# A two-layer decoder trunk in float32 split pairs: 512-column U products, halves added in PSUM, and another order of TensorE's round

## The diff under test

The low parts of U slots 8 and later, which VectorE makes during the decoding, are placed at other points of it, and TensorE computes one more leading pair before the decoding's own matmuls. For pairs 17 to 63, xh and xl lie side by side in one tile, and the high part of U multiplies both in one matmul of 512 columns; the low part of U adds its 256 columns onto the first half. The two halves of a bank are then added (ScalarE copies the second half to SBUF, VectorE adds), and gelu, the multiplication with the gates and the sources of the split stay in PSUM banks 4 and 5. Each such pair takes both banks. TensorE's round becomes weighted(p), spread_wide, hidden_wide(p + 2), and hidden_wide waits for the whole weighing of the pair before it.

```diff
+AFTER = {1: EARLY + 3, 4: EARLY + 4, 7: EARLY + 5, 10: EARLY + 6, 13: EARLY + 7}
-        xh = sb("xh", [P, DC, SEQ], F32R)
-        xl = sb("xl", [P, DC, SEQ], F32R)
+        xx = sb("xx", [P, DC, 2, SEQ], F32R)
+        xh, xl = xx[:, :, 0, :], xx[:, :, 1, :]
...
+        def summed(j):
+            return psum[:, 4:6, j * SEQ:(j + 1) * SEQ]
...
+                def hidden_wide(i, p):
+                    w = [a.rearrange("p (e k n) -> p e k n", e=2, k=DC) for a in parts(L, u_slot(p))]
+                    if isinstance(i, int) and (2 * i + p) % QP == 1:
+                        pe.wait_ge(gelu_ok, L * PAIRS + 2 * i + p)
+                    else:
+                        pe.wait_ge(w_ok, L * PAIRS + 2 * i + p)
+                    for e in range(2):
+                        half(L, u_slot(p), e, i)
+                        for k in range(DC):
+                            pe.matmul(bank(4 + e, 512), w[0][:, e, k, :], xx[:, k, :, :].rearrange("p a t -> p (a t)"),
+                                      start=(k == 0), stop=False, skip_group_check=True)
+                            ins = pe.matmul(bank(4 + e, SEQ), w[1][:, e, k, :], xh[:, k, :], start=False, stop=(k == DC - 1),
+                                            skip_group_check=True)
+                    ins.then_inc(slot_used, 1)
...
-                for p in range(1, EARLY + 1):
+                for p in range(1, EARLY + 2):
                     hidden(0, p)
...
-                hidden(0, EARLY + 1)
+                hidden(0, EARLY + 2)
                 pe.wait_ge(rout_dve, L + 1)
                 for n in range(NB):
                     spread(q0 + n, n % 2, n)
-                    if n % 2 and n > 1:
-                        hidden(0, EARLY + 1 + n // 2)
+                    if n in AFTER:
+                        hidden(0, AFTER[n])
+                hidden(0, QP)
...
+                hidden_wide(0, LEAD)
+                def rounds(quarter, i):
+                    for k in range(2):
+                        p = quarter * QP + k
+                        weighted(i, p)
+                        if quarter < QUARTERS - 1:
+                            spread_wide(q0 + (quarter + 1) * NB + 2 * i + k, k)
+                        hidden_wide(i, p + 2)
...
-                            hidden(i, p + 1)
-                            weighted(i, p)
-                            if quarter < QUARTERS - 1:
-                                spread_wide(q0 + (quarter + 1) * NB + 2 * i + k, k)
...
+                def gelu_wide(i, p):
+                    used(act, L, u_slot(p) + 4 * i)
+                    g = GL[:, p % 2, :].rearrange("p (e t) -> p e t", e=2)
+                    act.activation(g, summed(1), ACT.Copy).then_inc(hc_ok, 1)
+                    if not isinstance(i, int) or p < PAIRS - 1:
+                        high_half(L, u_slot(p + 1), i, 0)
+                    act.wait_ge(hs_ok, L * (PAIRS - QP - 1) + 2 * i + p - QP)
+                    to = g if isinstance(i, int) and (2 * i + p) % QP == 0 else summed(0)
+                    act.activation(to, summed(0), ACT.Gelu).then_inc(gelu_ok, 1)
+                    if not isinstance(i, int) or p < PAIRS - 1:
+                        high_half(L, u_slot(p + 1), i, 1)
...
+                        gelu_wide(i, p + 1)
+                        high_half(L, v_slot(p + 1), i, 0)
+                        if quarter < QUARTERS - 1:
+                            gates_out(quarter + 1, i, k)
+                        high_half(L, v_slot(p + 1), i, 1)
...
                 dve.tensor_tensor(c16, c16, last(gden[:, 0, :, :], TOPK), ALU.subtract).then_inc(ge_in, 1)
+                low_lead(EARLY)
...
+                low_lead(EARLY + 1)
                 n2 = T * PH * TOPK // 2
...
-                low_lead(EARLY)
...
-                low_lead(EARLY + 1)
...
                                   last(gden[:, 1, :, :], TOPK), ALU.mult).then_inc(rout_ok, 1)
+                low_lead(EARLY + 2)
...
+                def weigh_wide(i, p):
...
+                    dve.tensor_tensor(summed(0), summed(0), g, ALU.mult).then_inc(w1_ok, 1)
...
+                    dve.tensor_copy(hi_, summed(0)).then_inc(w2_ok, 1)
+                    dve.wait_ge(w2_ok, n + 1)
+                    dve.tensor_tensor(lo_, summed(0), hi_.bitcast(F32), ALU.subtract).then_inc(w_ok, 1)
...
+                def halves_added(i, p):
+                    n = L * (PAIRS - QP - 1) + 2 * i + p - QP
+                    dve.wait_ge(hc_ok, n)
+                    dve.tensor_tensor(summed(0), summed(0), GL[:, p % 2, :].rearrange("p (e t) -> p e t", e=2),
+                                      ALU.add).then_inc(hs_ok, 1)
...
                 for n in range(NB):
                     onehots(0, 0, n, first=(L == 0 and n < 2))
-                    if n % 2 and n < NB - 1:
-                        low_lead(EARLY + 2 + n // 2)
+                    if n in AFTER:
+                        low_lead(AFTER[n])
+                    elif n == NB - 2:
+                        low_lead(QP)
...
                             low(i, quarter * QP + k)
                             ahead(quarter, i, k)
-                            weigh(i, quarter * QP + k + 1)
+                            halves_added(i, quarter * QP + k + 1)
+                            weigh_wide(i, quarter * QP + k + 1)
                             pieces_added(quarter + 1, i, k)
```

More of the change, by code:

```diff
@@ L89 @@
 EARLY = 8
-assert NB == QP
+AFTER = {1: EARLY + 3, 4: EARLY + 4, 7: EARLY + 5, 10: EARLY + 6, 13: EARLY + 7}
+assert NB == QP and max(AFTER.values()) == QP - 1
 M_NORM = 0
@@ L337, in trunk @@
         b_ok, e_ok, a_ok, g_ps, g_ok = (sem(n) for n in ("b_ok", "e_ok", "a_ok", "g_ps", "g_ok"))
-        gm_ok = sem("gm_ok")
+        gm_ok, hc_ok, hs_ok = sem("gm_ok"), sem("hc_ok"), sem("hs_ok")
         gelu_ok, w_ok, acc_ps = sem("gelu_ok"), sem("w_ok"), sem("acc_ps")
@@ L844, in _ @@
                         spread(q0 + NB + 4 * i + k, k % 2)
-                for quarter in range(1, QUARTERS):
-                    with pe.Fori(0, QP // 2 - (quarter == QUARTERS - 1)) as i:
-                        for k in range(2):
-                            p = quarter * QP + k
-                            hidden(i, p + 1)
-                            weighted(i, p)
-                            if quarter < QUARTERS - 1:
-                                spread_wide(q0 + (quarter + 1) * NB + 2 * i + k, k)
-                hidden(0, PAIRS - 1)
+                hidden_wide(0, LEAD)
[6 more added lines that the diff above has]
+                        hidden_wide(i, p + 2)
+                for quarter in range(1, QUARTERS):
+                    with pe.Fori(0, QP // 2 - 1) as i:
+                        rounds(quarter, i)
+                    if quarter < QUARTERS - 1:
+                        rounds(quarter, QP // 2 - 1)
                 weighted(0, PAIRS - 2)
@@ L862, in _ @@
                 pe.wait_ge(pl_ok, L + 1)
-                pe.wait_ge(gelu_ok, PAIRS * (L + 1))
+                pe.wait_ge(w_ok, PAIRS * (L + 1))
                 half(L, S_PLEP, 0)
@@ L1108, in gelu @@
                     used(act, L, u_slot(p) + 4 * i)
[L1109 to L1114, removed]
+                    out_ = lead_slot(step * i + p) if p < QP else GL[:, p % 2, :]
                     src = bank(4 + p % 2, 512)
@@ L1136, in _ @@
                 act.activation(c16, c16, ACT.Exp).then_inc(ge_ok, 1)
-                lead(0, range(EARLY - 1, EARLY + 2))
+                lead(0, range(EARLY - 1, EARLY + 3))
                 act.wait_ge(rout_dve, L + 1)
@@ L1140, in _ @@
                     gates_out(0, 0, n)
-                    if n % 2 and 1 < n < NB - 1:
-                        lead(0, (EARLY + 1 + n // 2,))
+                    if n in AFTER:
+                        lead(0, (AFTER[n],))
                 gelu(0, QP)
@@ L1159, in _ @@
                     act.wait_ge(w_ok, L * PAIRS + quarter * QP)
[L1160 to L1168, removed]
+                    with act.Fori(0, QP // 2 - 1) as i:
+                        rounds(quarter, i)
+                    if quarter < QUARTERS - 1:
+                        rounds(quarter, QP // 2 - 1)
+                gelu_wide(0, PAIRS - 1)
                 high(L, v_slot(PAIRS - 1))
@@ L1666, in onehots @@
                     ins.then_inc(a_ok, 1)
+                def weigh_wide(i, p):
+                    n = L * PAIRS + 2 * i + p
+                    g = ar(p // QP % 2 * SEQ * QI, SEQ * QI)[:, bass.ds((2 * i + p % QP) * 512, 512)]
+                    g, hi_, lo_ = (v.rearrange("p (e t) -> p e t", e=2) if len(v.shape) == 2 else v
+                                   for v in (g, Wh[:, p % 2], Wl[:, p % 2]))
+                    dve.wait_ge(gelu_ok, n + 1)
+                    dve.tensor_tensor(summed(0), summed(0), g, ALU.mult).then_inc(w1_ok, 1)
+                    dve.wait_ge(w1_ok, n + 1)
+                    if isinstance(i, int):
+                        used(dve, L, v_slot(2 * i + p - 2))
+                    else:
```

(11 more changed lines are left out.)

## The computation

```python
def peer_ffn(x, w_q, sub_keys, u, v):
    q = (x @ w_q).reshape(b, s, PEER_HEADS, 2, PEER_DQ // 2)
    sc = jnp.einsum('bshcd,hcnd->bshcn', q, sub_keys)
    s1, i1 = lax.top_k(sc[..., 0, :], 16)
    s2, i2 = lax.top_k(sc[..., 1, :], 16)
    ...
    top_s, pos = lax.top_k(cand, 16)
    eidx = jnp.take_along_axis(cidx, pos, axis=-1)
    gate = jax.nn.softmax(top_s, axis=-1)
    ...
    hid = jax.nn.gelu(jnp.einsum('btd,bthkd->bthk', xb, u[eb]), approximate=False)
    w = (gb * hid)
    return jnp.einsum('bthk,bthkd->btd', w, v[eb])
```

## Baseline

| what | value |
|---|---|
| time, median of 3 runs | 2157.45 us (2156.95 to 2162.39) |
| time of the profiled execution | 2157.94 us |
| span of the profile | 2156.2 us |
| busy: PE, DVE, ACT, POOL | 96%, 76%, 44%, 40% |
| chain that ended last, by engine | PE 86%, DVE 5%, ACT 3%, issue 2%, POOL 2% |
| PE busy in 496 to 680 us, with the granted clock | 184.00 of 184.00 us, clock 1.00 |
| PE busy in 863 to 1046 us | 182.96 of 183.00 us, clock 1.00 |
| DVE busy in 496 to 680 / in 863 to 1046 us | 169.84 / 117.24 us |
| PE busy and granted clock in 300 to 310 us | 3.89 of 10.00 us, 0.90 |
| the same in 310 to 320 us | 9.93 of 10.00 us, 0.76 |
| the same in 330 to 340 us | 5.46 of 10.00 us, 0.60 |
| DVE L1689 (cast of a weighed pair to its high part), mean of 128 | 1660 ns |
| DVE L1691 (its low part), mean of 128 | 2057 ns |

### Its profile

One profiled execution on the slowest core, in us unless ns is written; L12 is line 12 of the kernel. 1 busy time (PEld: TensorE's weight loads), 2 busy tenths in 40 slices (PEclk: granted clock), 3 DMA queues, 4 the chain that ended last, 5 costly groups with the idle time before them and its releaser, 6 DMA issues.

```text
span 2156.2 us, 44566 instructions
## 1 busy us (share of the span) xinstructions
PE 2075.4 (96%) x16954; PEld 1894.2 (88%) x16974; DVE 1639.1 (76%) x2759; ACT 954.3 (44%) x1423; POOL 854.1 (40%) x360
## 2 busy tenths in 40 slices
PE   6989988999999999999989899899999999999998
PEld 6979988888999898999888799898798989989997
DVE  4563798998998999667354628989989989987773
ACT  5564443334444444434555544343344444444344
POOL 4534640003444444444555267200044344443444
PEclk9999999999999999999999999899999999999999
DMA  6403442444555445555444044334455544544553
GB/s 239 153 26 138 159 155 100 157 164 168 183 179 181 176 175 177 185 183 195 156 159 155 1 157 157 137 116 159 156 176 175 177 179 179 185 175 177 193 186 107
DMA packets 48521, 342.59 MB, mean 159 GB/s; under 512 B 5536, under 2 KB 6560, under 8 KB 7200
## 3 DMA queue, kind: packets, MB, share of 16 engines
q1 hardware_dynamic: 47984, 337.94, 43.9%
q10 hardware_dynamic: 432, 3.21, 0.4%
HBM read 340.08 MB, written 1.05 MB: 158 GB/s over the span
## 4 chain that ended last, share of the span: by engine, by line
PE 86%; DVE 5%; ACT 3%; issue 2%; POOL 2%; DMA 1%; SPq 0%; DVEq 0%; ACTq 0%; POOLq 0%
PE psum L455 26%; PE psum L456 25%; PE psum L457 25%; PE psum L774 2%; PE psum L783 1%; POOL wl L375 1%; ACT wh L363 1%; DMA ring<-stream 1%; DVE wl L375 1%; PE psum L674 1%; PE psum L598 1%; PE psum L744 1%; PE psum L469 1%; PE psum L666 1%; DVE arena L1661 1%
## 5 line engine op out<-in xcount | busy, mean ns | idle before, releaser
L375 POOL TENSOR_TENSOR wl<-ring,wh 128x1024 fp32r<-128x1024 f32 x336 | 829.3, 2489 | 1241.9 <-ACT wh L363 1238.6
L363 ACT ACTIVATE wh<-ring 128x1024 fp32r<-128x1024 f32 x628 | 627.9, 1047 | 378.2 <-PE psum L457 365.3
L455 PE MATMUL psum<-xh,wh 128*128 128x256 f32 (+1 forms) x2320 | 668.9, 288 | 13.1 <-DVE wl L375 12.2
L456 PE MATMUL psum<-xl,wh 128*128 128x256 f32 (+1 forms) x2320 | 660.3, 285 | 0.0
L457 PE MATMUL psum<-xh,wl 128*128 128x256 f32 (+1 forms) x2320 | 660.3, 285 | 0.0
L455 PEld LDWEIGHTS psum<-xh,wh 128*128 128x128 f32 (+1 forms) x2320 | 447.8, 193 | 15.5 <-issue 13.8
L456 PEld LDWEIGHTS psum<-xl,wh 128*128 128x128 f32 (+1 forms) x2320 | 448.1, 193 | 1.3
L457 PEld LDWEIGHTS psum<-xh,wl 128*128 128x128 f32 (+1 forms) x2320 | 447.5, 193 | 0.2
L455 PE MATMUL psum<-wh,Wh 128*128 128x512 f32 (+1 forms) x1056 | 412.9, 391 | 4.3 <-POOL Wl L1231 2.0
L456 PE MATMUL psum<-wl,Wh 128*128 128x512 f32 (+1 forms) x1056 | 408.8, 387 | 0.0
L457 PE MATMUL psum<-wh,Wl 128*128 128x512 f32 (+1 forms) x1056 | 407.7, 386 | 0.0
(11 more groups left out here) (236 smaller groups left out, 2062.0 us busy)
## 6 DMA issues: line engine op xcount, KB each, us to landing
ring<-stream SPq DMA_DIRECT2D x318, 1024.0 KB, 4.8
arena<-keys ACTq DMA_DIRECT2D x2, 1024.0 KB, 6.6
smr<-rows SPq DMA_DIRECT2D x1, 1090.0 KB, 11.0
smr<-rows ACTq DMA_DIRECT2D x1, 1090.0 KB, 5.4
h<-x SPq DMA_DIRECT2D x1, 1024.0 KB, 5.0
out<-h SPq DMA_DIRECT2D x4, 256.0 KB, 2.1
sm<-cols SPq DMA_DIRECT2D x1, 728.0 KB, 9.1
kst<-consts SPq DMA_DIRECT2D x1, 495.5 KB, 7.7
```

What stands on the lines that cost most here:

```text
L363: nc.scalar.activation(wh[:, buffer_of(L, n), c], ring[:, (L * SLOTS + n) % RING, c], ACT.Copy).then_inc(hi_ok, 1)
L375: eng.tensor_tensor(wl[:, b, c], ring[:, (L * SLOTS + n) % RING, c], wh[:, b, c].bitcast(F32), ALU.subtract).then_inc(done, 1)
L455: pe.matmul(o, a[0], b[0], start=start, stop=False, **kw)
L456: pe.matmul(o, a[0], b[1], start=False, stop=False, **kw)
```

## A guess before measuring

The prediction took TensorE to bound the rounds and summed 2157.45 - 18 (merged matmuls) - 14 (decoding) + 3 (quarter ends) = 2128 us, range 2110 to 2152.

## On the chip

Change in run time: -0.37%.

The changed kernel takes 2148.98 us (median of 11 runs, 2143.42 to 2155.62) against 2156.95 us of the kernel before (median of 11): ratio 0.9963, 95% interval 0.9946 to 0.9979. It is faster, by 8 us where 29 were forecast: just inside the stated range of 2110 to 2152, but little more than a quarter of the gain. Its profiled execution took 2148.03 us, span 2146.2 us.

What follows compares the result with a forecast made beforehand.

Steps and rivals of the forecast that it cites:

- the decoding: Decoding in each layer: early low part and one more leading pair fill TensorE's waits, 7 us per layer, 14 in all.
- the quarter starts: Where quarters of the experts meet: one weighing stays in SBUF, for which 3 us were allowed.
- TensorE bounds the rounds: Rounds: TensorE is busy 184.00 of 184.00 us; merged matmuls save 0.0123 us 16 times per pair, 18 us over 94 pairs.
- The chain of copy, add, gelu, multiply, cast and subtract: Single-buffered chain in the rounds: 4.7 us, to fit in weighted (5.5 us) plus spread (0.6 us, none in last quarter).
- The steps with a PSUM source escape GpSimd: VectorE's chain in the rounds: steps like the 0.69 us one; cast and subtraction from SBUF took 1660 and 2057 ns.
- The rival forecast: Rounds: PSUM steps wait for GpSimd or are slow, TensorE stalls 1.5 us in 94 rounds, about 2265 us; slower: 0.14.
- The clock was to add to the gain: Decoding: the granted clock falls to 0.76 and 0.60 after TensorE's gaps of 6.1 and 4.3 us in each layer.

## Afterwards

### Why the gain was 8 us and not 29

**The main cause.** The change gives TensorE 0.2 us per round, 17.5 us in all, and takes 13 us back at four places: the second U product of each of the two middle quarters of the experts, in either layer. There TensorE waits up to 2.8 us, 10.3 us in the four, until the pair before is weighed (its gelu multiplied by the gates and split in two parts). Since the new U product fills both PSUM banks that hold such products, it can't start earlier. VectorE comes late to it: it has weighed one pair from SBUF (1.8 us), and its one-hot factors then stand behind GpSimd for 2.2 us. With the weighing put ahead of the factors on VectorE, nothing else changed, the kernel took 2135.79 us, 13 us less. The rounds of the four waits are 2.7 to 2.9 us longer than the steady 11.58, and a lower granted clock behind a wait adds to it (in layer 2 the clock was 0.86 in the 12 us around the first one, and that round took 16.14 us instead of 14.3). The rest of the shortfall is the decoding, which was to give 14 us and gave 1 to 3. Two terms of the sum were thus mis-sized: the quarter starts by 10 us, the decoding by 11 to 13.

**TensorE bounds the rounds, and three matmuls of 256 columns cost 0.0123 us more than one of 512 and one of 256 (18 us in all).** Right in mechanism: the round of a middle quarter fell from 11.78 to 11.58 us. With the weighing put first the pairs of the two layers are 8.70 and 8.79 us shorter than before, 17.5 in all, but that the total came so close is in part luck. In the last quarter only 0.11 us of 0.20 came: there the pair of a 512- and a 256-column matmul starts every 0.353 us (16 of them from 906.35 to 911.99 us) instead of every 0.347, and why is open. On the other hand the kernel before had some rounds of 11.89 to 11.98 us where quarters meet, which are gone (0.7 us more per layer).

**The chain of copy, add, gelu, multiply, cast and subtract fits, barely, in the V products of a pair plus the spread.** Right in the steady rounds: four VectorE steps of 0.69 to 0.70 us each, and TensorE waits in none of them, also in the last quarter without a spread. The window was counted from when the halves are there, though, and not from when VectorE is free.

**The steps with a PSUM source escape GpSimd.** Right. The cast and the subtraction, 1660 and 2057 ns on average before, take 0.69 us each while GpSimd runs. The Trainium skill says so too, under "SBUF — State Buffer", section "Who interferes with whom": a VectorE instruction with at most one SBUF input, outside the two-port modes, does not contend with GpSimd, and one with two SBUF inputs contends with a GpSimd instruction that reads SBUF. This case agrees on both: 0.69 us for the first kind, 2.96 us instead of 0.75 for the one-hot factors of the second. The rival forecast, in which they still wait and TensorE loses some 1.5 us in each of 94 rounds (141 us, so 2269 rather than the 2265 given), did not come.

**"At quarter ends one weighing stays in SBUF; I allow 3 us."** This step failed. The place was right, the size was not: 13 us. The allowance took the weighing alone. The factors behind it, pushed into GpSimd's run, were left out, though they have two SBUF inputs. With most of GpSimd's work in the rounds left out, the four rounds took 12.2 to 12.5 us instead of 14.3 to 16.1, so the collision is about 2 of the 2.7 to 2.9 us.

**"I take 7 us per layer, 14 in all" for the decoding.** This failed too. The gap of TensorE that was to be filled, 6.1 us per layer, was, and the new decoding alone, without the new rounds, moved the kernel by 1.4 us, a ratio of 0.9995 (0.9982 to 1.0008). The wait moved: total waits of TensorE in the decoding fell from 12.6 us per layer to 10.3 and 11.2 only. VectorE's low parts, now earlier, let TensorE wait 1.7 us before the decoding's own matmuls, which the prediction had counted in (at 2.3 us). The 7 us had no working of their own: 6.1 less 2.3 leave 3.8, so the rest had to come from the waits for one-hot factors (4.3 us, 5.4 with a shorter one) and from the clock. That is the step that it had wrong: these waits didn't shrink, they grew to 7.1 us in one layer and 7.9 in the other. By taking one more leading product ahead, six and not seven were left to cover 16 spreads, so the spreads came in threes, and factors are kept in two buffers. VectorE must wait until a spread has freed one. With nearly all its low parts between spreads left out, the five waits stayed at 7.1 us; with groups of two and six spreads at the end they became 8.1 us, mostly at other places. A third buffer was not tried. The clock was to add to the gain. In the one profile of the changed kernel the decoding of layer 2 was 5.8 us shorter, some 4.4 of them with the granted clock at 1.00 instead of 0.92, and that of layer 1 was 1.0 us shorter; the medians don't show such a gain.

The terms add up nearly: 17.5 us from the products, less 13 us at the quarter starts, and from the decoding 1.4 us (put into the kernel before) to 3.0 (put on top of the new rounds, 2152.03 to 2148.98) make 6 to 7.5 us; 8 were measured.

### What to carry to other kernels

When a change replaces a double buffer by a single one, look for the round in which the freeing engine is busy with something else, not at the steady one: here the steady rounds had no wait and four odd ones cost 13 us. On an in-order engine put the chain that frees the buffer first and the work that is needed a round later behind it. A gap in a stretch where two engines feed each other is only gained if the work that fills it isn't missing later; count the products that cover the rest, and the buffers between the engines.

### What the runs showed of the hardware

- From 256 to 512 columns a matmul's step grew from 0.1198 to 0.2273 us, with TensorE busy throughout and the granted clock at 1.00. That is 0.42 ns a column, and it leaves 12 ns at either width that don't go with the columns. Merging two products of 256 columns into one saves them once: in the steady middle rounds the merged pair took 0.347 us, as 0.1198 and 0.2273 add up to.
- Two short multiplications of one-hot factors (128x512, 16 bit) that take 0.75 us together took 2.96 us when GpSimd had started 0.16 us before them, an operation of 2.50 us.
- After waits of 2.6 to 2.8 us the granted clock fell to its lower level for a while in some cases and not in others: of the four rounds with such a wait in the changed kernel's profile one took 16.14 us and three 14.3 to 14.4. With the decoding put back as it was before, and the same four waits, all four took 15.7 to 17.3 us in that kernel's profile.
